# A hybrid diffusion step on eight cores: the head's casting weight loads wait for the small tables and the first four token tiles

## The chip, the cores and the metric

One Trainium2 chip, eight of its cores. Each core runs the same program on its own tokens, with no exchange between cores. The metric is the device time in microseconds of the slowest core.

## What is computed

Two layers of a backbone, each on 32 prompts of 256 tokens and 4 samples of 1024 tokens, width 1024. The even layer joins a diagonal state space model (S5, both directions) and differential attention; the odd layer mixes tokens by a two-dimensional Fourier transform. Cut to what the head of the program works on:

```python
def _modulate_input(x, cond, w_mod_l, b_mod_l):
    m = silu(cond) @ w_mod_l + b_mod_l
    shift, scale, gate = split(m, 3)
    return _ln(x) * (1.0 + scale) + shift, gate

def _even_layer(x, cond, ...):
    h, gate = _modulate_input(x, cond, w_mod_l, b_mod_l)
    u_a, z_a, q, k, v, z_b = split(h @ w_in, ...)
    y_a = S5(u_a)       # per group: dt = exp(log_dt); a = exp(lr*dt) * (cos(li*dt), sin(li*dt));
                        # input matrix b scaled by ((a - 1) / lambda); scan over tokens
    lam = exp(sum(lq1*lk1)) - exp(sum(lq2*lk2)) + lam_init
    y_b = diff_attention(q, k, v, lam)      # rotary embedding on the samples
    return post_norm(x, gate, concat(y_a * ..., y_b * ...) @ w_out), ...
```

All inputs are float32 in HBM; the kernel holds weights and most activations in bfloat16.

## The kernel before

Each core holds 1536 tokens as 12 tiles of 128 (8 of one long sequence or of four prompts, 4 of two more prompts). The program is written by hand, one list of instructions for each engine: `pe_program`, `act_program`, `dve_program`, `pool_program` (GpSimd) and `sp_program` (SyncE). Each list runs in its written order, and an instruction waits by semaphores for what it needs. Every completed transfer raises its tile's own semaphore (`Slots`).

**Who loads what.** SyncE's list (lines 1796 to 1819) issues the transfers without a change of type, in this order: `cc` (the condition), `LDT`, `LR`, `LI` (log_dt and the two parts of lambda, 32 KB each), four copies of 64 numbers into `lq` broadcast to 128 partitions, `ident`, token tiles 0 to 3 (`xin`, 512 KB each, into a ring of four buffers), `BR` and `BI` (512 KB each), four rows of `bmod`. Then it goes on with token tiles 4 to 11, each after the buffer is free (`xn` of the tile four before), and with the later tables (`psw` and others).

GpSimd's list loads the weights, which are cast from float32 to bfloat16 on the way. `load` (line 1591) puts them into a ring of five slots of 1 MB, and waits for the matmuls that used a slot before. In the head these are `wmod` 0 to 3, `wq` 0, then the rope tables; they fill the ring, so the next one, `wu` 0 (line 1616), waits for the first `wmod` matmuls on TensorE.

**The head on the other engines.** VectorE starts with `prep_small` (line 1147): `LR` and `LI` times `dt`, which ScalarE has made from `LDT`; the products of `lq` for lambda; then a long row of small products that makes the powers of the S5 coefficients. After it comes `ln_in` (line 1118): per token tile the statistics (two BATCH_NORM_STATS2 and an aggregate), then, after ScalarE's square root, the scale and shift of the tile before; ScalarE then writes the normalised copy `xn` (line 766). The scale of tile p stands behind the statistics of tile p + 1 in VectorE's list. TensorE's list begins with `mod_row` of the four `wmod` slots, after waits for `identb`, `ident` and `pswb`; VectorE makes `pswb` behind the last tile of `ln_in`. Then come the transposes of `xn`, and the first projections, with `wq`.

Of the kernel before, what the change touches and what calls it, by code (L numbers as in the profile page):

```python
# [1585 lines left out]
def pool_program(q, e, K, dma):  # L1586
# [4 lines left out]
    def load(lab, src, kt, n, done):  # L1591

        i = count[0] % 5
        count[0] += 1
        K.table[("slot",) + lab] = i
        if held[i]:
            q.wait_ge(*held[i])
        e.dma_start(out=K.wr[i][:, 0:kt * n], in_=src).then_inc(*dma.up(f"wr{i}", *lab))
        held[i] = done
# [8 lines left out]
        e.dma_start(out=K.V[h % 2][:, 0:2, :], in_=dr["cache_v"][h]).then_inc(*dma.up(f"Vc{h % 2}", "Vc", h))  # L1608

    e.memset(K.mhalf[:], -0.5).then_inc(*q.up("mhalf"))  # L1610
    for n in range(4):
        load(("wmod", 0, n), dr["wmod"][0, n], 8, 512, ("mod", 0, n))
    load(("wq", 0), dr["win_e"][4], 8, 512, ("qk", "q", 3, 2))
# [316 lines left out]
def build_once(table):  # L1930
# [15 lines left out]
    with contextlib.ExitStack() as es:  # L1946
        sems = Sems(nc, es, table)
        with contextlib.ExitStack() as es1:
            K = Kern(nc, dr, es1, table)
            dma = Slots(sems)  # L1950
            with nc.Block() as block:
                @block.tensor
                def _(e):
                    pe_program(Prog(e, sems, "pe_done"), e, K)

                @block.scalar
                def _(e):
                    act_program(Prog(e, sems, "act_done"), e, K)

                @block.vector  # L1960
                def _(e):
                    dve_program(Prog(e, sems, "dve_done"), e, K)

                @block.gpsimd
                def _(e):
                    pool_program(Prog(e, sems, "pool_done"), e, K, dma)

                @block.sync
                def _(e):
                    sp_program(Prog(e, sems, "sp_done"), e, K, dma)  # L1970
# [162 lines left out]
```

## Time and profile before

| | us |
|---|---|
| median of 3 runs (2143.84 to 2145.95) | 2145.32 |
| the profiled execution | 2142.43 |
| its span on the slowest core, core 3 | 2140.9 |
| spans of cores 0 to 7 | 2138.9, 2131.8, 2138.8, 2140.9, 2133.3, 2140.1, 2135.5, 2139.7 |

Busy shares of the span on core 3: TensorE 67%, VectorE 56%, ScalarE 37%, GpSimd 4%. The 40 slices of the span show that TensorE does nothing in the first two (107 us), while the DMA engines are 80% busy in the first and 30% in the second. The rows below are of core 3 unless the group names another; times on a core count from the start of its span.

### The profile page before, as it was taken

What the parts mean: (1) busy time and instruction counts of PE and PEld (TensorE: products, weight loads), DVE (VectorE), ACT (ScalarE), POOL (GpSimd) and SP (SyncE); (2) the same over time, 40 slices, a digit from 0 to 9 for tenths busy, and PEclk for the clock granted to TensorE, in tenths of its full rate; (3) what the DMA queues carried; (4) which work ended last, traced back from release to release, by engine and by line L of the source; (5) the groups of instructions that cost most, each with busy time, mean ns of one, the idle gap of its engine ahead of it and who ended that gap; (6) DMA issues with size and microseconds to landing.
All of it is one profiled execution on the core that took longest, in us unless ns stands there. A gap on an engine that the chain in (4) does not pass through costs nothing.

```text
span 2140.9 us, 27756 instructions; the slowest of 8 cores (2131.8 to 2140.9 us)
## 1 busy us (share of the span) xinstructions
PE 1425.4 (67%) x8668; PEld 748.4 (35%) x8668; DVE 1201.7 (56%) x2478; ACT 789.9 (37%) x1615; POOL 89.6 (4%) x127
## 2 busy tenths in 40 slices
PE   0068887768901820077676767659559999999896
PEld 0044443323401510043444444434234444444342
DVE  0765447748776877637667676757832231111167
ACT  0622322224301710055888788862333331111011
POOL 0000000002100000020000000000000000000000
PEclk9988999887955965588889898979879999999998
DMA  8352225437800300067412122222532110333233
GB/s 154 103 115 78 59 65 132 125 119 169 172 17 17 106 30 0 4 152 135 90 36 55 46 55 50 50 59 89 136 74 40 20 21 21 59 59 60 39 129 128
DMA packets 81184, 164.32 MB, mean 77 GB/s; under 512 B 37448, under 2 KB 43336, under 8 KB 74384
## 3 DMA queue, kind: packets, MB, share of 16 engines
q0 software_dynamic: 23568, 61.82, 18.2%
q1 hardware_dynamic: 57472, 100.73, 14.7%
q8 instruction: 73, 1.20, 0.2%
q14 instruction: 71, 0.58, 0.1%
HBM read 169.37 MB, written 51.79 MB: 103 GB/s over the span
## 4 chain that ended last, share of the span: by engine, by line
PE 38%; DVE 32%; issue 11%; ACT 10%; DMA 6%; DVEq 1%; SPq 0%; ACTq 0%; POOL 0%; POOLq 0%
PE m_ps L708 8%; DVE m_q L1347 5%; ACT m_X L945 5%; DVE m_zz L1345 4%; DVE m_X L1349 4%; PE m_ps L623 4%; PE m_ps L697 4%; DVE m_X L1140 3%; PE m_ps L660 3%; ACT m_Y L754 2%; PE m_ps L526 2%; DVE m_stats L1098 2%; PE m_ps L468 2%; DVE m_X L1233 2%; DMA m_lq<-lk 2%
## 5 line engine op out<-in xcount | busy, mean ns | idle before, releaser
L754 ACT ACTIVATE m_Y<-m_ps 128x512 bf16<-128x512 f32 (+3 forms) x368 | 201.5, 571 | 287.8 <-PE m_ps L322 93.1
L1395 DVE TENSOR_REDUCE m_nmx<-m_ps 128x1 f32<-128x1280 f32 (+1 forms) x192 | 217.1, 1131 | 61.8 <-PE m_ps L526 42.9
L945 ACT ACTIVATE m_X<-m_ps,m_nmx 128x1280 bf16<-128x1280 f32 (+1 forms) x192 | 199.3, 1038 | 16.6 <-DVE m_rz L1402 11.5
L708 PE MATMUL m_ps<-m_X,m_wr 128*128 128x512 bf16 x768 | 173.6, 379 | 2.6 <-DMA m_X<-m_U 2.6
L492 PE MATMUL m_ps<-m_identf,m_X 128*96 128x128 f32 x8 | 2.6, 425 | 234.4 <-DVE m_X L1349 233.8
L1528 DVE SCALAR_TENSOR_TENSOR m_Y<-m_ps,m_bfno,m_X 128x512 bf16<-128x512 f32 x48 | 36.1, 751 | 214.9 <-PE m_ps L708 214.9
L526 PE MATMUL m_ps<-m_X 128*128 128x512 bf16 (+1 forms) x384 | 107.3, 395 | 65.2 <-ACT m_X L945 62.9
L754 ACT ACTIVATE m_X<-m_ps 128x128 f32<-128x128 f32 (+3 forms) x216 | 86.2, 430 | 120.7 <-PE m_ps L468 37.5
L542 PE MATMUL m_ps<-m_identb,m_X 128*128 128x128 bf16 x704 | 105.8, 232 | 20.4 <-ACT m_junk L964 14.0
L1347 DVE TENSOR_TENSOR m_q<-m_a,m_zz 128x128 f32<-128x128 f32 (+1 forms) x256 | 98.9, 387 | 28.0 <-DVE m_zz L1345 1.8
L1040 ACT ACTIVATE m_X<-m_ps 128x512 f32<-128x512 f32 x48 | 28.7, 597 | 216.6 <-PE m_ps L697 216.6
L708 PEld LDWEIGHTS m_ps<-m_X,m_wr 128*128 128x128 bf16 x768 | 75.1, 98 | 93.4 <-issue 3.0
L543 PE MATMUL m_ps<-m_dg,m_X 128*128 128x128 bf16 x704 | 106.3, 233 | 0.0
L1345 DVE TENSOR_TENSOR m_zz<-m_X 128x64 f32<-128x64 f32 (+1 forms) x256 | 85.5, 334 | 30.7 <-DVE m_X L1349 2.3
L330 PE MATMUL m_ps<-m_H,m_wr 128*128 128x512 bf16 x384 | 100.1, 416 | 1.8 <-ACT m_H L774 1.6
L1349 DVE TENSOR_TENSOR m_X<-m_q 128x64 f32<-128x64 f32 (+1 forms) x256 | 85.3, 333 | 27.8 <-DVE m_q L1347 1.4
L287 PE MATMUL m_ps<-m_wr,m_sc 128*2 128x512 bf16 x96 | 26.0, 427 | 109.4 <-ACT m_X L766 109.4
L608 PE MATMUL m_ps<-m_wr,m_Y 128*128 128x512 bf16 x384 | 86.2, 388 | 13.4 <-DMA m_wr<-wout_o 12.3
L1140 DVE TENSOR_TENSOR m_Y<-m_ps,m_Y 128x512 bf16<-128x512 f32 x64 | 40.4, 683 | 96.4 <-PE m_ps L330 96.4
L558 PE MATMUL m_ps<-m_X,m_Y 128*128 128x128 bf16 x704 | 59.7, 229 | 47.7 <-ACT m_Y L754 47.6
L542 PEld LDWEIGHTS m_ps<-m_identb,m_X 128*128 128x128 bf16 x704 | 72.7, 104 | 53.6 <-issue 47.0
L697 PE MATMUL m_ps<-m_H,m_wr 128*128 128x512 bf16 x384 | 90.7, 379 | 0.5 <-ACT m_U L754 0.5
(185 smaller groups left out, 2609.1 us busy)
## 6 DMA issues: line engine op xcount, KB each, us to landing
m_wr<-wmod POOLq DMA_DIRECT2D x12, 1024.0 KB, 16.9
m_wr<-win_e POOLq DMA_DIRECT2D x12, 1024.0 KB, 11.6
m_X<-xin SPq DMA_DIRECT2D x24, 512.0 KB, 4.4
m_wr<-win_o POOLq DMA_DIRECT2D x8, 1024.0 KB, 16.4
m_wr<-wfno POOLq DMA_DIRECT2D x8, 1024.0 KB, 10.0
nk<-m_X SPq DMA_DIRECT2D x24, 256.0 KB, 2.3
nv<-m_Y SPq DMA_DIRECT2D x24, 256.0 KB, 2.9
zs<-m_Y SPq DMA_DIRECT2D x16, 384.0 KB, 2.5
```

Of the source, the lines that this page charges most:

```text
L526: mm = e.matmul(K.bank(3 * m, 3)[:, c0:c0 + n], lhsT=Qt[:, qs], rhs=Kt[:, c0:c0 + n], start=True, stop=True)
L542: e.matmul(po, lhsT=K.Pm[i % 2][0][:, ks], rhs=K.identb[:], start=True, stop=False)
L543: mm = e.matmul(po, lhsT=K.Pm[i % 2][1][:, ks], rhs=K.dg[i % 2][:], start=False, stop=True)
L697: mm = e.matmul(K.bank(b), lhsT=wz[:, kt, (ot % 4) * 128:(ot % 4 + 1) * 128], rhs=K.hT[:, kt, ts], start=(kt == 0), stop=(kt == 7))
L708: mm = e.matmul(K.bank(b), lhsT=wf[:, kt, (ot % 2) * 128:(ot % 2 + 1) * 128], rhs=K.mixedT[:, kt, ts], start=(kt == 0), stop=(kt == 15))
L754: e.activation(out=out, in_=in_, func=AF.Copy, scale=scale).then_inc(*q.up(*label))
L945: e.activation(out=K.Pm[i % 2][m][:, 0:n], in_=K.bank(3 * m, 3)[:, 0:n], func=AF.Exp, bias=K.nmx[:, c:c + 1], scale=1.0, accum_out=K.Z[:, ...
L1140: e.tensor_tensor(out=o, in0=a, in1=b, op=op).then_inc(*q.up(*label))
L1345: e.tensor_tensor(out=zz, in0=K.Xp[:, :, :, ls, k], in1=K.Xp[:, :, :, ls, k + 1], op=ALU.add).then_inc(*q.up())
L1347: e.tensor_tensor(out=K.q12[:, :, :, :, 0:nl], in0=K.a8[:, :, :, :, 0:nl], in1=zz2, op=ALU.mult).then_inc(*q.up())
L1349: e.tensor_tensor(out=K.Xp[:, :, :, ls, k + 1], in0=K.q12[:, 0, :, :, 0:nl], in1=K.q12[:, 1, ::-1, :, 0:nl], op=ALU.add).then_inc(*q.up())
L1395: e.reduce_max(out=K.nmx[:, c:c + 1], in_=K.bank(3 * m, 3)[:, 0:256 if kind else 1280], axis=AX.X, negate=True).then_inc(*q.up("nm", i, m))
```

## The change

Ahead of GpSimd's first weight load stand ten waits: for the six small tables, and for token tiles 0 to 3. Nothing else is changed; what was behind the first load is still behind it.

```diff
     e.memset(K.mhalf[:], -0.5).then_inc(*q.up("mhalf"))
+    for small in ("cc", "LDT", "LR", "LI", "lq", "ident"):
+        q.wait_ge(small)
+    for tt in range(4):
+        q.wait_ge("xin", tt)
     for n in range(4):
         load(("wmod", 0, n), dr["wmod"][0, n], 8, 512, ("mod", 0, n))
     load(("wq", 0), dr["win_e"][4], 8, 512, ("qk", "q", 3, 2))
```

GpSimd's list at the head, before. The tile `m_wr` is the ring of weight slots, `m_Y` holds the rope tables, and a semaphore that begins with d_ counts a transfer:

```order
L1610 MEMSET m_mhalf 128x12
L1598 DMA m_wr<-wmod 128x4096 x4
L1598 DMA m_wr<-win_e 128x4096
L1614 DMA m_Y<-ropeC 128x1024
L1615 DMA m_Y<-ropeS 128x1024
L1598 DMA m_wr<-win_e 128x4096 [waits pe_done] x3
```

The same place now:

```order
L1610 MEMSET m_mhalf 128x12
L1598 DMA m_wr<-wmod 128x4096 [waits d_cc,d_LDT,d_LR,d_LI,d_lq,d_ident,d_xin0,d_xin1,d_xin2,d_xin3]
L1598 DMA m_wr<-wmod 128x4096 x3
L1598 DMA m_wr<-win_e 128x4096
L1618 DMA m_Y<-ropeC 128x1024
L1619 DMA m_Y<-ropeS 128x1024
L1598 DMA m_wr<-win_e 128x4096 [waits pe_done] x3
```

The order of the loads is the same; the first of them waits for ten transfers of SyncE's queue. On the four other engines no instruction and no wait differs.

## Rows read from the trace of the kernel before

**Rows 1.** Chain of waits, 40 to 112 us: start, us, what

```profile
5.34 42.13 DMA m_lq<-lk
```

**Rows 2.** Order of time: start, us, engine, line, operation [idle before <- releaser]

```profile
5.98 0.26 ACT L1045 ACTIVATE m_X<-m_X 128x64 f32<-128x64 f32 x1
...
20.97 0.36 DVE L1140 TENSOR_TENSOR m_X<-m_X 128x64 f32<-128x64 f32 x2 [20.97 <-DMA m_X<-lam_im]
...
47.57 0.36 DVE L1140 TENSOR_TENSOR m_zz<-m_lq 128x64 f32<-128x64 f32 x2 [26.24 <-DMA m_lq<-lk]
...
77.92 1.28 DVE L1098 BATCH_NORM_STATS2 m_stats<-m_X 128x6 f32<-128x512 f32 x2
...
87.24 1.29 DVE L1098 BATCH_NORM_STATS2 m_stats<-m_X 128x6 f32<-128x512 f32 x2 [1.84 <-DMA m_X<-xin]
...
89.25 1.24 ACT L766 ACTIVATE m_X<-m_X,m_nmr,m_rstd 128x1024 bf16<-128x1024 f32 x1
...
106.07 1.29 DVE L1098 BATCH_NORM_STATS2 m_stats<-m_X 128x6 f32<-128x512 f32 x2 [1.87 <-DMA m_X<-xin]
...
109.39 8.51 PE L287 MATMUL m_ps<-m_wr,m_sc 128*2 128x512 bf16 x32 [109.39 <-ACT m_X L766]
```

**Rows 3.** Order of time, GpSimd's first weight issues

```profile
1.58 2.27 POOL L1598 DMA_DIRECT2D m_wr<-wmod  x4 [0.41 <-issue]
```

**Rows 4.** DMA queues, 10 to 20 us: packets, MB, share of 16 engines

```profile
q0 software_dynamic: 219, 1.55, 96.7%
q1 hardware_dynamic: 218, 0.05, 3.8%
```

**Rows 5.** Order of time, SyncE's issues

```profile
83.03 18.05 SPq L1811 DMA_DIRECT2D m_X<-xin  x8
...
103.96 0.43 SPq L1814 DMA_DIRECT2D m_nz<-nz  x1
```

**Rows 6.** DMA issues, 101 to 108 us: engine, count, KB, us to landing

```profile
m_H<-pswap SPq DMA_DIRECT2D x1, 64.0 KB, 5.0
...
m_Dcol<-ssm_d SPq DMA_DIRECT2D x1, 32.0 KB, 3.0
```

**Rows 7.** Order of time, GpSimd's next issue and VectorE beside it

```profile
110.76 4.63 DVE L1140 TENSOR_TENSOR m_X<-m_Y,m_X 128x1024 f32<-128x1024 f32 x4 [1.66 <-ACT m_X L766]
...
113.27 0.53 POOL L1598 DMA_DIRECT2D m_wr<-win_e  x1 [107.83 <-PE m_ps L287]
```

**Rows 8.** Order of time of core 2, VectorE

```profile
43.22 0.36 DVE L1140 TENSOR_TENSOR m_zz<-m_lq 128x64 f32<-128x64 f32 x2 [22.72 <-DMA m_lq<-lk]
...
101.41 1.29 DVE L1098 BATCH_NORM_STATS2 m_stats<-m_X 128x6 f32<-128x512 f32 x2 [0.74 <-DMA m_X<-xin]
```

**Rows 9.** DMA queues, 50 to 60 us

```profile
q1 hardware_dynamic: 670, 2.37, 58.7%
```

**Rows 10.** DMA issues, 0 to 5 us, us to landing last

```profile
m_wr<-win_e POOLq DMA_DIRECT2D x1, 1024.0 KB, 39.5
...
m_Y<-ropeS POOLq DMA_DIRECT2D x1, 256.0 KB, 44.8
```

**Rows 11.** DMA issues of core 2, 0 to 60 us

```profile
m_Y<-ropeS POOLq DMA_DIRECT2D x1, 256.0 KB, 39.9
```

**Rows 12.** The tensor wmod, its five loads from 0 to 150 us

```profile
DMA to landing us min/median/max: 11.3/23.1/34.5
```

**Rows 13.** DMA queues, 1555 to 1560 us

```profile
q0 software_dynamic: 98, 0.68, 80.8%
q1 hardware_dynamic: 98, 0.34, 22.5%
```

**Rows 14.** Chain of waits, 1505 to 1575 us

```profile
1539.66 20.90 DMA m_X<-xin
```

**Rows 15.** DMA issues, 1536 to 1540 us

```profile
x1s<-m_X SPq DMA_DIRECT2D x1, 512.0 KB, 13.1
```

**Rows 16.** Line 1811, token tiles 4 to 11

```profile
DMA to landing us min/median/max: 3.8/4.3/5.2
```

## The prediction

> **What bounds the kernel now.** I read the chain of waits first. Its longest piece in the head of the program, 42.13 us, is one small transfer: the last of four copies of 64 numbers into the tile lq, issued at 5.34 us and landed at 47.47 [rows 1]. The order of time shows who sat there: VectorE, idle for 26.24 us until it comes, and before that until 20.97 for the table lam_im [rows 2]. Behind that wait everything goes in a row. VectorE's small preparation (prep_small) starts at 47.57; the layer norm's statistics of token tile 0 start at 77.92, of tile 4 at 87.24 and of tile 11, the last, at 106.07; and TensorE's first matmul of the whole program is at 109.39, released by ScalarE's last normalised copy [rows 2]. So a microsecond by which tile 11 is earlier is a microsecond of the whole program, unless something else is late there.
>
> Why does a 32 KB copy take 42 us? The seven casting loads (four wmod, wq, ropeC, ropeS) are issued from 1.58 on [rows 3], and from 10 to 20 us the DMA engines finished 219 packets of the casting queue (1.55 MB, 96.7% of their time) and 218 packets of SP's queue, with 0.05 MB in them [rows 4]: one for one, a packet of some 7 KB for one of some 0.25 KB. Around 104 us, with no casting load about, SP's issue of such a small transfer took 0.43 us [rows 5] (I take 0.47, with a gap to the next), and transfers of 32 and 64 KB landed 3.0 to 5.0 us after issue [rows 6].
>
> **What the change adds.** One instruction's worth of waiting on GpSimd's queue: the first casting load now waits for ten DMA semaphores. Behind it on that queue stand the other six loads of the head; nothing else, since the next load waits for TensorE anyway (113.27 in the trace [rows 7]). Who needs them: the first matmul (wmod), the first projection (wq), the rotation (rope tables). No instruction moves on any other engine. The checks of the semaphores themselves I take as nothing: GpSimd is idle there until 113 us.
>
> **Step 1, the tables.** SP's list ahead of the tiles is 9 transfers from 1.07 us at 0.47 us each. The last copy of lq, the eighth, is then issued at about 4.3 instead of 5.34, and lands 3.0 to 5.0 later [rows 6], at 7.3 to 9.3; I take 8.3, and 8.4 for VectorE's start. That is 39.2 us ahead of 47.57 on this core. ScalarE's exponential, which VectorE needs too, ended at 6.24 already [rows 2], so it isn't late. On core 2, the earliest, the start was 43.22 [rows 8], so the shift there is 34.8 us.
>
> **Step 2, when the weights start.** The four tiles are issued by 6.8. Alone, SP's queue moved 670 packets of 4 KB between 50 us and some 56.5 [rows 9], 1.2 us for a 512 KB tile of 128 packets; four take 5 us from about 7, plus some 1.5 us to the semaphore: 13.5. Bounds are 11 and 20 (the same tiles at half that rate, behind the copies). So the casting loads start at 13.5 and not at 1.58.
>
> **Step 3, how long they last.** Before, ropeS was issued at 4.85 and landed 44.8 later, at 49.65 [rows 10]: 48.1 us after the first issue. On core 2 it was 39.9 after issue, so about 43.2 in all [rows 11]. From 13.5 that makes an end of 56.7 to 61.6; I take 59. The fourth wmod lands at most 34.5 after its issue [rows 12], so by 50, and wq 39.5 after its own [rows 10], by 55.
>
> **Step 4, the collision.** prep_small (47.57 to 77.92, 30.35 us) and tiles 0 to 3 (landed, as before) go as they did, but 39.2 earlier. So SP issues tile 4 not at 83.03 [rows 5] but at 43.8, and now the casting queue is busy until 59. Tiles 4 and 5 thus go one packet for one. The nearest row is 1555 to 1560 us: 98 packets of each queue in 5 us, the hardware queue's 0.34 MB [rows 13]. At that rate a tile's 128 packets take 6.5 us, not 1.2. A harsher row stands beside it: a tile issued at 1539.66 landed 20.90 later [rows 14], as a 512 KB store ahead of it took 13.1 [rows 15]. So tile 4 takes 4.2 us at the best (87.24 less 83.03), 13.1 at the worst; with 2.7 us of fixed time and 6.5 of packets it is 9.2, landing at 53. Tile 5 follows at about 59.5, when the casting loads have ended, and tile 6 at 61.
>
> Then the ring of four buffers sets the pace. Statistics of a tile to the end of the normalised copy of the tile before it take 3.25 us (87.24 to the end of the copy that starts at 89.25 [rows 2]); a freed buffer is refilled 4.3 us after its issue [rows 16]; a tile costs VectorE some 2, by the 1.29 of its statistics and four short operations. From tile 5 at 60: tile 6 at 62, tile 7 at 64, 8 at 67.6, 9 at 69.6, 10 at 71.6, and 11 at 75.3, or 16 after the end of the casting loads. Unhindered it would have been 106.07 less 39.2, or 66.9. The collision takes back some 8 us of 39 on this core.
>
> What follows tile 11 keeps its lengths. The first matmul moves to about 79, the wmod tiles were in by 50, wq by 55 against a first projection at some 112. If the loads came later than that, they would be the next to wait for; there are 29 us of cover for wmod.
>
> The Trainium skill, in DMA: Bandwidth & Descriptors, section Queues, rings and completion order, states that a DMA engine goes round its queues and changes at packet boundaries. That rule speaks for the change where the copies are tiny and against it where tiles 4 and 5 now meet the casting queue; the trace agrees (219 to 218, and 98 to 98). Were the two queues served by bytes instead, the time would be nearer to that of the first rival.
>
> **The sum.** Which core ends last matters, as all wait for tile 11 at about the same absolute time now. From tile 11 to the end it was 2140.9 less 106.07, 2034.8, on core 3, and 2138.8 less 101.41, 2037.4, on core 2 [rows 2, 8]. By step 3's end for each core: core 3 ends the loads at 61.6, tile 11 at 77.6, span 2112.4; core 2 at 56.7, 72.7 and 2110.1. So the span goes from 2140.9 to about 2111.5, 29.4 less. The profiled execution took 2142.43 for its span of 2140.9, the median of the runs is 2145.32; taken from the median that is **2116**.
>
> **Rivals.**
> *No collision.* The casting loads end sooner (with nothing but 4 KB packets beside them), or the tiles get through. Then each core keeps its whole shift: core 2, 2138.8 less 34.8, is the last at 2104.0, 36.9 less: 2108. For it: the loads' last two, the rope tables, have a quarter of a weight's size [rows 10], so that the queue thins out just as the tiles come. Against it: 98 to 98.
> *A longer collision.* The wait ends at 20, the loads last 50, tile 11 is at 86, span 2122.5, time 2127. For it: the transfer of 20.90 us.
> *GpSimd writes its descriptors late*, because VectorE is now at work when it does (in prep_small), where it was idle. Were the loads held up until prep_small ends at 38, they would end at 84, tile 11 at 100, and 6 us of gain were left: 2139. Against it: at 113.27 the same issue took 0.53 us while VectorE worked through from 110.76 to 115.39 [rows 7]. The Trainium skill, in SBUF — State Buffer, has VectorE and GpSimd share a port pair that some VectorE operations lock, so that descriptors wait; no row here shows that.
> *The copies are slow by themselves*: 512 rows of 256 bytes out of four, not the casting queue's fault. Then the change does not do what it says, and the time is 2140 to 2146, within 0.2% most likely. Against it: lam_im, queued before lq and no broadcast, waited until 20.97 too [rows 2].
> *The weights become the last* (slower): the first matmul waits for the fourth wmod, 36 us after the new start. That is later than 109.39 if the wait ends after 73 us, and costs a microsecond for each one beyond; at 85 it is 2157. SP would have to move its 2 MB at under some 32 GB/s with an otherwise empty DMA, against 1.2 us for a tile.
>
> **How the numbers follow.** Forecast 0.64 (2109 to 2122), no collision 0.13, longer collision 0.14, late descriptors 0.02, slow copies 0.04, weights last 0.03. A range of 2107 to 2126 leaves out the last three and about half of the tails of the others. A measurement can tell some 0.2% here, 4.3 us: faster 0.94 (a quarter of the slow copies' 0.04 with it), same 0.03, slower 0.03.
>
> **What would show it.** VectorE's wait for lq ends near 8.4 (over 12: step 1 wrong); the first casting issue at 11 to 20; ropeS landed at 55 to 62; a new wait of VectorE for tiles 4 and 5, five to ten microseconds together, and 98-to-98 packets there; tile 11 at 72 to 78; the first matmul waiting for ScalarE's copy and not for wmod. If the gain of the head shows in the first matmul but not at the end, a later stage has taken it back.

## The result and the profile after

The changed kernel takes 0.9878 of the time of the kernel before, with a 95% interval of 0.9864 to 0.9891; on the median of before in these runs, 2145.04 us, that is 2118.9, some 26 us less. Of its eight timed runs four fell in a slow state, in which the cores of one die show a lower granted clock, and are left out here, as such runs are in every ratio and median below. Its profiled execution took 2116.49 us. The slowest core is core 3 as before, so its rows can be laid beside those of before. Three of the eight cores (core, span, granted TensorE clock):

```profile
core 2: 2109.0 us, clock 0.854
core 3: 2114.9 us, clock 0.851
...
core 7: 2102.6 us, clock 0.858
```

The chain of waits of the changed kernel on core 3, 0 to 120 us (start, us, what), in its two longest waits on a transfer. They answer to [rows 1]:

```profile
4.33 7.84 DMA m_lq<-lk
...
49.56 12.80 DMA m_X<-xin
```

The wait of 42.13 us for lq has become one of 7.84, and a new one has appeared that before was 5.2 at most: a token tile, number 5, that takes 12.80 us from the release of its buffer. The order of time of the same core, with the columns of [rows 2] and [rows 3]:

```profile
12.26 0.36 DVE L1140 TENSOR_TENSOR m_zz<-m_lq 128x64 f32<-128x64 f32 x2 [5.72 <-DMA m_lq<-lk]
...
21.15 2.27 POOL L1598 DMA_DIRECT2D m_wr<-wmod  x4 [19.98 <-DMA m_X<-xin]
...
42.60 1.28 DVE L1098 BATCH_NORM_STATS2 m_stats<-m_X 128x6 f32<-128x512 f32 x2
...
47.71 4.11 SPq L1815 DMA_DIRECT2D m_X<-xin  x3
...
59.44 1.29 DVE L1098 BATCH_NORM_STATS2 m_stats<-m_X 128x6 f32<-128x512 f32 x2 [9.35 <-DMA m_X<-xin]
...
62.52 1.29 DVE L1098 BATCH_NORM_STATS2 m_stats<-m_X 128x6 f32<-128x512 f32 x2 [1.16 <-DMA m_X<-xin]
...
77.72 1.28 DVE L1098 BATCH_NORM_STATS2 m_stats<-m_X 128x6 f32<-128x512 f32 x2 [1.04 <-DMA m_X<-xin]
...
81.04 9.79 PE L287 MATMUL m_ps<-m_wr,m_sc 128*2 128x512 bf16 x32 [81.04 <-ACT m_X L766]
...
97.00 2.46 DVE L1111 TENSOR_TENSOR m_Y<-m_ps,m_Y 2x512 f32<-2x512 f32 x4
```

VectorE's row behind lq, called its start from here on, begins 35.3 us earlier (47.57 to 12.26). Tile 0 is 35.3 earlier too, so prep_small and what feeds it kept their lengths. Tile 4 (the one at 59.44) is only 27.8 earlier: here VectorE sat idle for 9.35 us, and before for 1.84. Tile 11 is 28.35 earlier, the first matmul 28.35, and the span 26.0.

The DMA queues of the changed kernel on core 3 (packets, MB, share of 16 engines), from 10 to 20 us, from 47.7 to 51 us and from 52 to 57 us:

```profile
q1 hardware_dynamic: 860, 2.73, 95.3%
```

```profile
q0 software_dynamic: 75, 0.49, 98.2%
```

```profile
q0 software_dynamic: 79, 0.65, 75.1%
q1 hardware_dynamic: 82, 0.34, 19.0%
```

The last two are the collision. Tile 4, asked for at 47.71, shares the engines with the casting queue. In the first 3.3 us no packet of it is finished, while 75 of the casting queue are; from 52 us on the two queues go one packet for one. Us to landing of the last rope table and of the four copies into lq, on the same core, answering to [rows 10]:

```profile
m_Y<-ropeS POOLq DMA_DIRECT2D x1, 256.0 KB, 39.9
m_lq<-lq SPq DMA_DIRECT2D x2, 32.0 KB, 4.2
m_lq<-lk SPq DMA_DIRECT2D x2, 32.0 KB, 6.3
```

ropeS was issued at 24.41, so the casting loads ended at 64.3, 43.2 us after they began.

The eight cores differ: on them the casting loads start at 16.9 to 21.3 us, and tile 11 at 72.9 to 78.2. Where a run below is shown on another core than core 3, the averages over the eight cores stand beside it. For tile 11 they are 103.2 before and 75.9 in the changed kernel; from VectorE's start to tile 11, 58.4 before and 63.7 now.

### The profile page after: what moved, and what is told of

Its sections match the earlier page's. It is cut to its first block, busy times and chain, and to the rows that moved or that the text cites. A ratio compares the mean times of both kernels' runs of the same rounds, so it can differ in the third digit from the quotient of the medians.

```text
span 2114.9 us, 27766 instructions; the slowest of 8 cores (2102.6 to 2114.9 us)
## 1 busy us (share of the span) xinstructions
PE 1434.1 (68%) x8668; PEld 752.1 (36%) x8668; DVE 1201.3 (57%) x2478; ACT 789.9 (37%) x1615; POOL 89.6 (4%) x127
## 4 chain that ended last, share of the span: by engine, by line
PE 39%; DVE 32%; issue 11%; ACT 11%; DMA 5%; DVEq 1%; SPq 0%; ACTq 0%; POOL 0%; POOLq 0%
PE m_ps L708 8%; ACT m_X L945 5%; DVE m_q L1347 5%; DVE m_zz L1345 4%; DVE m_X L1349 4%; PE m_ps L623 4%; PE m_ps L697 4%; DVE m_X L1140 3%; PE m_ps L660 3%; PE m_ps L526 2%; ACT m_Y L754 2%; DVE m_stats L1098 2%; PE m_ps L468 2%; DVE m_X L1233 2%; DMA m_X<-xin 2%
## 5 line engine op out<-in xcount | busy, mean ns | idle before, releaser
L542 PE MATMUL m_ps<-m_identb,m_X 128*128 128x128 bf16 x704 | 105.5, 232 | 20.3 <-ACT m_junk L964 14.3
L1349 DVE TENSOR_TENSOR m_X<-m_q 128x64 f32<-128x64 f32 (+1 forms) x256 | 85.3, 333 | 27.8 <-DVE m_q L1347 1.4
L468 PE MATMUL m_ps<-m_wr,m_H 128*128 128x512 bf16 x384 | 90.3, 400 | 1.2 <-DVE m_X L1320 1.2
```

Of the source, the lines that this page charges most:

```text
L468: mm = e.matmul(K.bank(b), lhsT=K.hT[:, kt, tt * 128:(tt + 1) * 128], rhs=wv[:, kt, :], start=(kt == 0), stop=(kt == 7))
L542: e.matmul(po, lhsT=K.Pm[i % 2][0][:, ks], rhs=K.identb[:], start=True, stop=False)
L1349: e.tensor_tensor(out=K.Xp[:, :, :, ls, k + 1], in0=K.q12[:, 0, :, :, 0:nl], in1=K.q12[:, 1, ::-1, :, 0:nl], op=ALU.add).then_inc(*q.up())
```

## The experiments

The theory, A: the head of the program moves as a whole by what VectorE starts earlier, and gives back what tiles 4 to 11 lose beside the casting queue. The rivals are named in the expectations. All ratios are to the kernel before, with 95% intervals; rows are of the slowest core unless another is named.

**Without the tiles in the wait.** Are the four tiles needed in it?

```diff
     for small in ("cc", "LDT", "LR", "LI", "lq", "ident"):
         q.wait_ge(small)
-    for tt in range(4):
-        q.wait_ge("xin", tt)
```

> The change without its waits for the four token tiles: the casting loads start when the six small tables have landed, at about 12.3 us in place of 21.1. Theory A (the head moves as a whole, and what it gives back is the time that token tiles 4 to 11 lose beside the casting queue): tiles 0 to 3 now go one packet for one, 6.5 us each, and are in by about 39, before the statistics want them at 42.6; b_re and b_im follow until some 52; the casting loads end at about 58 and not 64; tile 4 at 58, tile 11 at 75 to 76 (77.7 in the changed kernel): 2116 to 2119. Rival B (the tiles' free run is what the change gains by): tile 0 is late, tile 11 at 88 or more, 2130 or more.

Measured: 0.988 (0.9861 to 0.990), the same as the change. Order of time on core 1:

```profile
13.74 2.27 POOL L1598 DMA_DIRECT2D m_wr<-wmod  x4 [12.57 <-DMA m_identf<-ident]
...
56.64 1.29 DVE L1098 BATCH_NORM_STATS2 m_stats<-m_X 128x6 f32<-128x512 f32 x2 [5.74 <-DMA m_X<-xin]
...
75.63 1.28 DVE L1098 BATCH_NORM_STATS2 m_stats<-m_X 128x6 f32<-128x512 f32 x2
...
78.94 9.20 PE L287 MATMUL m_ps<-m_wr,m_sc 128*2 128x512 bf16 x32 [78.94 <-ACT m_X L766]
```

Tile 11 is where theory A had it, 75.6 (75.2 on the average of the cores). Rival B falls: tile 0's statistics start 30.4 us after VectorE's start (43.41 and 13.04), as before, so the tiles 0 to 3 land in time beside the casting queue, and waiting for them buys nothing that shows. The waits for the small tables carry the gain.

**The collision taken away.** The change, with wq and the rope tables held until the last token tile has landed:

```diff
         load(("wmod", 0, n), dr["wmod"][0, n], 8, 512, ("mod", 0, n))
+    for tt in range(4, 12):
+        q.wait_ge("xin", tt)
     load(("wq", 0), dr["win_e"][4], 8, 512, ("qk", "q", 3, 2))
```

> The change, and the last three casting loads of the head (wq and the two rope tables) wait for token tiles 4 to 11 too. Theory A: the four wmod end at about 49, so tile 4, issued at 47.7, lands at some 52 to 53 in place of 59.4, tile 11 at some 71 to 72 in place of 77.7; wq is issued at about 72 and lands 10 us later, wanted at about 110: 6 us less than the changed kernel, about 2113. Rival C (tiles 4 to 11 are late for another reason, the ring of four buffers or the memory): the same as the changed kernel, 2117 to 2120.

Measured: 0.9859 (0.9841 to 0.9876), 2112.95 us median. Order of time on core 3, and the casting queue there from 50 to 55 us:

```profile
50.42 18.39 SPq L1817 DMA_DIRECT2D m_X<-xin  x8
...
54.17 1.29 DVE L1098 BATCH_NORM_STATS2 m_stats<-m_X 128x6 f32<-128x512 f32 x2 [1.37 <-ACT m_X L766]
...
72.55 1.29 DVE L1098 BATCH_NORM_STATS2 m_stats<-m_X 128x6 f32<-128x512 f32 x2 [0.86 <-DMA m_X<-xin]
...
75.85 0.59 PE L287 MATMUL m_ps<-m_wr,m_sc 128*2 128x512 bf16 x1 [75.85 <-ACT m_X L766]
```

```profile
q0 software_dynamic: 4, 0.00, 0.1%
```

Tile 4 is now in within 3.75 us of being asked for, and not after 11.7. VectorE had started later in this run than in the changed kernel (14.97 against 12.26), and still tile 11 is 5.2 earlier. On the average of the cores it is 57.9 us from VectorE's start to tile 11, against 63.7 in the changed kernel and 58.4 before: nothing of the collision is left. At the end the interval still overlaps that of the change (0.9864 to 0.9891); it is the head that tells the two apart. The collision is a cause of lost time there, as A has it; rival C falls.

**No wait, but lq out of the way.** The kernel before; VectorE's work on lq moves behind prep_small, ScalarE's exponential of it behind its copies of the powers:

```diff
         tt(S["ldi"], K.LI, S["dt"], ALU.mult)
-        q.wait_ge("lq")
-        tt(lprod[:, 0, :], K.lq[:, 0, :], K.lq[:, 1, :], ALU.mult)
-        tt(lprod[:, 1, :], K.lq[:, 2, :], K.lq[:, 3, :], ALU.mult)
...
             tt(S[o], t3, S["den"], ALU.mult)
+        q.wait_ge("lq")
+        tt(lprod[:, 0, :], K.lq[:, 0, :], K.lq[:, 1, :], ALU.mult)
+        tt(lprod[:, 1, :], K.lq[:, 2, :], K.lq[:, 3, :], ALU.mult)
```

The sum over these products goes with them, and `nlam` stands behind `ln_in`.

> The kernel before, without any wait on the casting queue; only VectorE's work on lq (two products and a sum) stands behind prep_small, and ScalarE's exponential and the difference made of it later still. Theory A: VectorE starts its long row when lam_im lands, at 21 in place of 47.6, and ends it at 51; tiles 0 to 3 land at 50 to 56 as before, and tile 4, issued at about 57 with the casting loads over, is not held up: tile 11 at 78 to 80, so about as much gain as the change brings, 2117 to 2122. Rival D (the gain is that of a queue put in order, and is not to be had without the wait on it): 2138 to 2145.

Measured: 0.9899 (0.9881 to 0.9916), 2122.71 us median. Order of time on core 0:

```profile
21.84 0.36 DVE L1140 TENSOR_TENSOR m_X<-m_X 128x64 f32<-128x64 f32 x2 [21.84 <-DMA m_X<-lam_im]
...
57.35 18.48 SPq L1812 DMA_DIRECT2D m_X<-xin  x8
...
79.91 1.28 DVE L1098 BATCH_NORM_STATS2 m_stats<-m_X 128x6 f32<-128x512 f32 x2 [0.97 <-DMA m_X<-xin]
...
83.27 8.77 PE L287 MATMUL m_ps<-m_wr,m_sc 128*2 128x512 bf16 x32 [83.27 <-ACT m_X L766]
```

Tile 11 fell where A put it (78 to 80; 78.8 on the average of the cores); the time is just above its range. Rival D falls: most of the change's gain is to be had with the casting queue left as it was, by not letting VectorE's whole row stand behind one starved table.

**All twelve tiles in the wait.** This drives the loads to the point where they must be last:

```diff
-    for tt in range(4):
+    for tt in range(12):
         q.wait_ge("xin", tt)
```

> The change with waits for all twelve token tiles in place of four. Theory A: the tiles go unhindered, tile 11 is done at 70 to 72 in place of 77.7, but the loads start only then; the fourth wmod lands 34.5 us later at about 106, the matmuls on it end at about 108, against 90.8 in the changed kernel and 117.9 before; wq is in by 113, in time. The weights are the last: 2133 to 2137. Rival C (the loads have cover to spare): as fast as the unhindered tiles allow, 2112 to 2114.

Measured: 0.9918 (0.9902 to 0.9934), 2126.34 us median, between the two expectations: slower than the change, so the loads have no cover of that size, but some 9 us faster than A said. Order of time on core 3:

```profile
72.79 2.27 POOL L1598 DMA_DIRECT2D m_wr<-wmod  x4 [71.63 <-DMA m_X<-xin]
...
105.56 3.57 PE L287 MATMUL m_ps<-m_wr,m_sc 128*2 128x512 bf16 x8 [2.49 <-DMA m_wr<-wmod]
...
109.06 6.98 PE L295 MATMUL m_ps<-m_identf,m_Y 2*128 2x2 f32 x32
...
109.31 0.68 DVE L1111 TENSOR_TENSOR m_Y<-m_ps,m_Y 2x512 f32<-2x512 f32 x1 [5.38 <-PE m_ps L287]
```

The matmuls on the fourth wmod do end at 109.1, as expected (108). What A had wrong is what that is to be compared with. In the kernel before they ended at 117.9 (109.39 and 8.51), but VectorE added the bias to their results (L1111) only after its preparation of b and the first operands. The order of time of the kernel before, core 3:

```profile
125.36 2.46 DVE L1111 TENSOR_TENSOR m_Y<-m_ps,m_Y 2x512 f32<-2x512 f32 x4
...
126.17 6.95 PE L295 MATMUL m_ps<-m_identf,m_Y 2*128 2x2 f32 x32 [8.27 <-DVE m_Y L1111]
```

So the path goes from tile 11 over VectorE, and the first matmuls beside it had 7.5 us to spare. The next matmuls on the path (L295) move from 126.17 to 109.06, 17.1 us, and 0.9918 of 2146 is 17.6 less. That agrees.

**The copies by themselves.** The change; lq reads 128 rows of a table in place of one row 128 times. The input is that row, repeated, so the numbers are the same:

```diff
-    e.dma_start(out=K.lq[:, i, :], in_=dr[nm].partition_broadcast(128))
+    e.dma_start(out=K.lq[:, i, :], in_=dr[nm])
```

> The change, and the four copies into lq read 128 rows of a table of the same numbers in place of one row 128 times. Theory A with E (the copies are slow in themselves because every packet reads the same 256 bytes): lq lands at 6 to 8 in place of 12.2, ident and the tiles move up with it, the casting loads start at 15 to 17 in place of 21.1 and end at 58 to 60, tile 11 at 73 or so: 4 to 5 us less than the changed kernel, 2113 to 2115. Rival F (SP's queue takes that long to begin on any of its transfers): lq at 12, the casting loads at 21, 2117 to 2120.

Measured: 0.9867 (0.9849 to 0.9885), 2117.17 us median, against 0.9878 of the change: not told apart at the end, and above the 2113 to 2115 that A with E expected. The head tells them apart. Us to landing, and order of time, on core 4:

```profile
m_lq<-lk SPq DMA_DIRECT2D x2, 32.0 KB, 2.4
m_identf<-ident SPq DMA_DIRECT2D x1, 64.0 KB, 3.3
```

```profile
7.17 0.36 DVE L1140 TENSOR_TENSOR m_zz<-m_lq 128x64 f32<-128x64 f32 x2 [0.30 <-DMA m_lq<-lk]
...
17.93 2.27 POOL L1598 DMA_DIRECT2D m_wr<-wmod  x4 [16.77 <-DMA m_X<-xin]
...
55.75 1.28 DVE L1098 BATCH_NORM_STATS2 m_stats<-m_X 128x6 f32<-128x512 f32 x2 [10.74 <-DMA m_X<-xin]
...
74.36 1.29 DVE L1098 BATCH_NORM_STATS2 m_stats<-m_X 128x6 f32<-128x512 f32 x2 [0.77 <-DMA m_X<-xin]
```

The copies land in 2.4 us in place of 6.3, VectorE starts 5.1 earlier, the casting loads 3.2. Rival F falls on its mechanism, though the time lies in its range: SP's queue isn't slow to begin, it was the broadcast from one row. But tile 11 is only 3.4 earlier, near what the casting loads moved and not what VectorE moved: tile 4 now keeps VectorE waiting 10.74 us. On the average of the cores VectorE starts 4.7 earlier, the loads 2.6 and tile 11 1.9.

**VectorE early, the queue as it was.** That last reading as an experiment of its own: the waits of the change, put into the kernel with lq behind prep_small:

```diff
     e.memset(K.mhalf[:], -0.5).then_inc(*q.up("mhalf"))
+    for small in ("cc", "LDT", "LR", "LI", "lq", "ident"):
+        q.wait_ge(small)
+    for tt in range(4):
+        q.wait_ge("xin", tt)
```

> The change, and VectorE's work on lq stands behind prep_small, so that VectorE starts at 6.2 in place of 12.3. Theory A (what ends last is the casting queue, which starts at 21 all the same and ends at 64): tile 4 is asked for at 42, meets a full queue, and lands at 53 to 56; tile 11 at 75 to 77 in place of 77.7: 2115 to 2119, so of 6 us hardly more than 2 show. Rival G (the head's start is what counts, the collision is a fixed toll): all 6 us, 2112 to 2113.

Measured: 0.9879 (0.9865 to 0.9892), 2120.16 us median, not to be told from the change's 0.9878, and a microsecond above A's range. Order of time on core 0:

```profile
19.14 2.28 POOL L1599 DMA_DIRECT2D m_wr<-wmod  x4 [17.99 <-DMA m_X<-xin]
...
36.90 1.28 DVE L1098 BATCH_NORM_STATS2 m_stats<-m_X 128x6 f32<-128x512 f32 x2
...
55.74 1.28 DVE L1098 BATCH_NORM_STATS2 m_stats<-m_X 128x6 f32<-128x512 f32 x2 [11.34 <-DMA m_X<-xin]
...
75.90 1.29 DVE L1098 BATCH_NORM_STATS2 m_stats<-m_X 128x6 f32<-128x512 f32 x2 [1.52 <-DMA m_X<-xin]
```

Tile 0 is 5.7 us earlier than on core 3 of the changed kernel, tile 11 only 1.8, and the loads had begun 2.0 earlier on this core. On the average of the cores tile 0 is 5.7 earlier too, the loads begin at 20.3 against 19.8, and tile 11 comes at 76.0 against 75.9: nothing of the earlier start is left. Rival G falls. In the changed kernel the casting queue is what sets the head, not VectorE's start.

**Better versions.** First wq late and lq from rows together, in the changed kernel:

```diff
+    for tt in range(4, 12):
+        q.wait_ge("xin", tt)
     load(("wq", 0), dr["win_e"][4], 8, 512, ("qk", "q", 3, 2))
...
-    e.dma_start(out=K.lq[:, i, :], in_=dr[nm].partition_broadcast(128))
+    e.dma_start(out=K.lq[:, i, :], in_=dr[nm])
```

> The change with both: wq and the rope tables wait for tiles 4 to 11, and lq is read from rows. Theory A with E: nothing collides with tile 4 and VectorE starts at about 7 to 8, so tile 11 is 57.5 later, at 65 to 66 in place of 72.6 without the rows: 2106 to 2108. Rival F: as without the rows, 2112 to 2114.

Measured: 0.9838 (0.9809 to 0.9866), 2108.33 us median. Core 3, and its DMA queues from 42 to 45 us:

```profile
7.66 0.36 DVE L1140 TENSOR_TENSOR m_zz<-m_lq 128x64 f32<-128x64 f32 x2 [0.57 <-DMA m_lq<-lk]
...
66.10 1.29 DVE L1098 BATCH_NORM_STATS2 m_stats<-m_X 128x6 f32<-128x512 f32 x2 [1.27 <-DMA m_X<-xin]
...
69.41 9.38 PE L287 MATMUL m_ps<-m_wr,m_sc 128*2 128x512 bf16 x32 [69.41 <-ACT m_X L766]
```

```profile
q0 software_dynamic: 44, 0.23, 45.0%
q1 hardware_dynamic: 23, 0.09, 26.9%
```

With wq out of the way, most of VectorE's earlier start reaches tile 11, about as A and E said: on the average of the cores VectorE starts 6.0 us earlier than with wq late alone, and tile 11 comes 4.8 earlier. The collision isn't quite gone, as tile 4, asked for at 43.11, meets the end of the fourth wmod. Then, on top of these two edits, lq behind prep_small and the tables alone in the wait:

```diff
-    for tt in range(4):
-        q.wait_ge("xin", tt)
```

> Tables alone as the wait, wq and the rope tables after tile 11, lq read from rows, and VectorE's work on lq late. Theory A: VectorE at 6.2, the four wmod from 9 to some 42 with tiles 0 to 3 and b_re, b_im between them, tile 4 asked for at 41 and in by 46; tile 11 at 62 to 65: 2102 to 2106. Rival G's toll would leave it at 2108 or more.

Measured: 0.983 (0.9817 to 0.9844), 2109.9 us median. Core 7:

```profile
8.74 2.28 POOL L1599 DMA_DIRECT2D m_wr<-wmod  x4 [7.58 <-DMA m_identf<-ident]
...
47.97 1.28 DVE L1098 BATCH_NORM_STATS2 m_stats<-m_X 128x6 f32<-128x512 f32 x2 [3.66 <-DMA m_X<-xin]
...
65.72 1.29 DVE L1098 BATCH_NORM_STATS2 m_stats<-m_X 128x6 f32<-128x512 f32 x2 [1.57 <-DMA m_X<-xin]
...
69.08 9.01 PE L287 MATMUL m_ps<-m_wr,m_sc 128*2 128x512 bf16 x32 [69.08 <-ACT m_X L766]
```

Both are ahead of the change. The second is clear of its interval (0.9864 to 0.9891); the first overlaps it by 0.0002. The last two edits add nothing that shows over the one before, and A's 2102 to 2106 was missed; the time lies where G had it, though G's mechanism had fallen. Tile 4, asked for at 41.94 and expected by 46, was in at 48, beside the end of the fourth wmod (from 42 to 45 us, 56 packets of the casting queue and 32 of SyncE's), and tile 11 came at 65.7 and not at 62 to 65. Between core 3 of the changed kernel and core 7 here the first matmul moves by 12.0 us, and the time by some 10. That needs no further loss: on the average of the cores tile 11 moves by 10.4, from 75.9 to 65.4.

## Why the prediction was right, and where its steps missed

The forecast, 2116 with its own range of 2109 to 2122, holds the 2118.9, and the mechanism is the one that was forecast: a shift of the whole head by the time VectorE had waited for lq, less a collision of the next token tiles with the casting queue. The first half is shown by the kernel that only moves VectorE's work on lq (0.9899), the second by the head of the run with wq late, and by the earlier start that bought nothing (0.9879). That the time came so close owes something to errors that cancelled (see the sum). Of the steps:

- **Step 1, the tables: mis-sized.** VectorE's start was put at 8.4 and came at 12.26, by the prediction's own bound (over 12) wrong. The durations of [rows 6] were of transfers from distinct rows; the two broadcasts of lk took a median of 6.3, and the last of them 7.84. The rival of copies that are slow by themselves was thus right about 5 us of the 42, and wrong about the other 35.
- **Step 2, the start of the weights: mis-sized, outside its bounds** of 11 to 20 at 21.15 (16.9 to 21.3 on the eight cores). Two terms were too small. The issue of the four tiles, taken as done by 6.8, ended at 10.4; with lq from rows it ended at 7.4 and the loads began at 17.93, so the copies account for 3.2 of the 7.7 us. The rest is the tiles themselves: from their issue to the start of the weights went 10.8 us, where 6.7 was forecast from [rows 9]. From 10 to 20 us the engines were busy for 95.3% of the time with 2.73 MB of SyncE's queue, and in [rows 9] for 58.7% with 2.37 MB: a byte took them longer here, and why isn't shown.
- **Step 3, how long they last: at the short end.** 43.2 us on core 3, where the sum took 48.1 for this core, and 41.0 to 43.2 on the eight cores, against 43.2 to 48.1. The end, at 64.3 and not at 59 (55 to 62 was the sign given for ropeS), carries step 2's error.
- **Step 4, the collision: right in kind, tile 4's terms too small.** Tile 4 took 11.7 us (9.2 forecast, 13.1 the worst bound). Its first packets finished some 4 us after its issue, where 2.7 was put for all fixed time, and from 52 to 57 us the queues went one for one (82 to 79) at 16 packets a microsecond, not the 20 of [rows 13]. Without collision tile 11 would have been at 106.07 less 35.3, 70.8; it was at 77.72, so 6.9 us were lost, against some 8 in the forecast (5.3 on the average of the cores). Tile 11 followed the end of the casting loads by 13.4 us and not by 16. The Trainium skill, in DMA: Bandwidth & Descriptors, section Queues, rings and completion order, states that a DMA engine goes round its queues and changes at packet boundaries. The trace agrees from 52 us on (82 to 79); in the 3.3 us after the issue, with 75 casting packets finished and none of the tile, it shows a delay of which the cause stays open.
- **What follows tile 11: the wrong neighbour.** The text took the first matmul as next on the path, with weights last from a wait's end at 73 us on. The path goes over VectorE's work at 110.76 to 125.36, and the matmuls beside it have 7.5 us more. Nor does the first matmul wait for the fourth wmod: with all twelve tiles in the wait the matmuls ran in four groups, load by load, and only the last 3.57 us stood behind the fourth. With the wait's end at 72.79 the kernel was thus still 0.8% faster than before. It did not touch the forecast, as no load came that late.
- **The sum.** On core 3 it put tile 11 at 77.6, and it came at 77.72. That is luck: the loads began 7.7 us later than forecast, lasted 4.9 less than was taken for this core, and tile 11 followed them 2.6 sooner. The sum then took the rest behind tile 11 as constant, 2034.8 on core 3, where it became 2037.2; so the span fell by 26.0 for a head 28.35 earlier. On the average of the eight cores the rest is 2034.2 before and 2034.0 after, between 2029 and 2039 on single cores, so these 2.4 us are scatter of the cores and not a loss by the change. Last, 2111.5 stands between the sum's two cores, though the slowest of them, 2112.4, sets the time.
- **The rivals.** *No collision* fell by the 9.35 us that VectorE waited for tile 4. *A longer collision* had the end of the wait (20 against 21.15), but the loads lasted 43.2 us and not 50. *Late descriptors* fell: the four issues took 2.27 us as before, with VectorE at work beside them. *Slow copies* were 5 us of the 42, as said. *Weights last* didn't come about; it took all twelve tiles in the wait to make it so.

## What to carry to other kernels

When many small tables and a few large casting loads start together, count packets, not bytes: here a table of 128 rows of 256 bytes took its turns against packets of 7 KB, and the engine whose long row begins with it started tens of microseconds late. Hold the large loads until the tables are in, but then look for the next small transfer that the moved loads now meet; here that ate a fifth of VectorE's gain on core 3, and holding wq and the rope tables back returned most of it to the head. Before anything is held, see whether the waiting work can simply stand later in its engine's list: that alone brought most of the change's gain.

## What the runs showed of the hardware that was not expected

Four copies of 256 bytes to 128 partitions, read from one row each, landed in a median of 4.2 (lq) and 6.3 us (lk) on core 3, with no casting load about, and ident behind them in 8.9; read from 128 distinct rows, they landed in 2.1 and 2.4 us (core 4), and ident in 3.3. On the eight cores lk took 5.5 to 7.8 us from one row and 2.4 to 2.7 from distinct rows.

In these traces a hardware transfer of 512 KB that starts beside a running casting queue finishes next to no packet for some 4 us, and then goes one for one: tile 4 in the changed kernel (none by 51 us, asked for at 47.71; then 82 to 79), and the store of [rows 15] (issued at 1539.29; one packet by 1544 us against 98 of the casting queue, then 33 to 32 in the next 2 us). Tile 4 of the kernel before, asked for at 83.03 with no casting load about, had its first packets finished by 84.
